# Two tick streams, half weight pieces and groups of 128, 128, 256, 256 and 256 tokens in an attention and expert-retrieval block

**Trace summary.** The page is one execution under the profiler, slowest core; times in us unless marked ns, Lnnn a source line. Parts: engine busy times, 40 slices in busy tenths (PEclk is TensorE's granted clock), DMA queues, the critical chain, the costliest instruction groups (busy, mean ns, idle before and its releaser), DMA issues.

```text
span 3746.0 us, 29138 instructions
## 1 busy us (share of the span) xinstructions
PE 2493.0 (67%) x9744; PEld 1119.8 (30%) x9744; DVE 2010.4 (54%) x4900; ACT 568.6 (15%) x1179; POOL 2237.7 (60%) x2076
## 2 busy tenths in 40 slices
PE   7888447688676567988776567997876653333334
PEld 5543214343222234444222134444322220000000
DVE  0102994464348963754448973674334995445440
ACT  1221010133011010433101110343201100000000
POOL 1000477675567775764666775685466767777774
PEclk9689778887888788987887778897787875566655
DMA  6224799998999999996999999998799999999997
GB/s 220 75 85 168 254 361 394 389 395 305 382 384 399 403 387 390 388 347 244 373 397 395 402 379 406 371 354 320 275 364 405 403 329 379 408 408 409 407 405 259
DMA packets 447734, 1294.16 MB, mean 345 GB/s; under 512 B 81040, under 2 KB 95384, under 8 KB 447456
## 3 DMA queue, kind: packets, MB, share of 16 engines
q0 software_dynamic: 295712, 1077.31, 74.6%
q1 hardware_dynamic: 151872, 214.99, 16.1%
HBM read 1274.03 MB, written 21.26 MB: 346 GB/s over the span
## 4 chain that ended last, share of the span: by engine, by line
PE 30%; DMA 25%; POOL 24%; issue 11%; DVE 8%; ACT 2%; SPq 0%; POOLq 0%; ACTq 0%; DVEq 0%
POOL v_rows L609 13%; POOL u_rows L599 11%; DMA v_rows<-in_peer_v,index_turned 10%; PE front L655 10%; DMA w_ring<-in_w_in 7%; PE sums L888 7%; DVE u_rows L1333 3%; DMA v_dram<-v_stage 2%; PE front L764 2%; PE front L696 2%; DMA wts_dram<-expert_wts 2%; PE front L724 2%; PE front L707 2%; PE front L644 2%; PE front L740 2%
## 5 line engine op out<-in xcount | busy, mean ns | idle before, releaser
L1333 DVE CUSTOM_DVE_ANT_0 u_rows<-u_rows,h 128x1024 f32<-128x1024 f32 x1024 | 1244.2, 1220 | 830.9 <-DMA u_rows<-in_peer_u,index_all 830.7
L609 POOL DMA_INDIRECT v_rows<-in_peer_v,index_turned x1024 | 1130.8, 1104 | 753.7 <-PE sums L888 474.4
L599 POOL DMA_INDIRECT u_rows<-in_peer_u,index_all x1024 | 1097.2, 1072 | 713.6 <-DVE index_all L1273 341.2
L888 PE MATMUL sums<-v_rows,expert_wts_spread 128*32 128x512 f32 x4096 | 721.0, 839 | 796.3 <-DMA v_rows<-in_peer_v,index_turned 796.0
L655 PE MATMUL front<-w_ring,hT 128*128 128x512 f32 x1280 | 622.4, 640 | 135.3 <-DMA w_ring<-in_w_in 135.3
L888 PEld LDWEIGHTS sums<-v_rows,expert_wts_spread 128*32 128x32 f32 x4096 | 133.1, 136 | 1261.4 <-DMA v_rows<-in_peer_v,index_turned 845.2
L655 PEld LDWEIGHTS front<-w_ring,hT 128*128 128x128 f32 x1280 | 255.8, 207 | 510.0 <-issue 364.3
L644 PE MATMUL front<-hT,w_ring 128*128 128x256 f32 x1024 | 235.1, 390 | 12.4 <-DMA w_ring<-in_w_in 9.5
L644 PEld LDWEIGHTS front<-hT,w_ring 128*128 128x128 f32 x1024 | 197.9, 195 | 64.3 <-issue 26.4
L907 ACT ACT_TABLE_LOAD x75 | 96.2, 1283 | 434.2 <-DVE dots L1333 170.0
L1171 DVE CUSTOM_DVE_ANT_0 ca_prob<-front,ca_bias 128x640 f32<-128x640 f32 (+4 forms) x64 | 42.1, 658 | 187.2 <-PE front L740 119.4
(11 more groups left out here) (121 smaller groups left out, 2083.2 us busy)
## 6 DMA issues: line engine op xcount, KB each, us to landing
w_ring<-in_w_in SPq DMA_DIRECT2D x40, 2048.0 KB, 19.0
w_ring<-in_peer_w_query SPq DMA_DIRECT2D x16, 2048.0 KB, 19.3
w_ring<-in_w_out SPq DMA_DIRECT2D x8, 2048.0 KB, 19.0
u_rows<-in_peer_u,index_all POOLq DMA_INDIRECT x1024, 8.5
v_rows<-in_peer_v,index_turned POOLq DMA_INDIRECT x1024
ca_bias<-bias_dram SPq DMA_DIRECT2D x32, 320.0 KB, 6.2
w_ring<-in_w_sb_proj SPq DMA_DIRECT2D x8, 1024.0 KB, 11.9
w_ring<-in_w_ca_proj SPq DMA_DIRECT2D x8, 1024.0 KB, 17.4
```

What stands on the lines that cost most here:

```text
L599: pool.indirect_dma_start(u_rows[:, n % RU, :], None, expert_u[0], bass.IndirectOffsetOnAxis(idx[:, chunk, n % GE:n % GE + 1], 0)).then_in ...
L609: pool.indirect_dma_start(v_rows[:, n % RV, :], None, expert_v[0], bass.IndirectOffsetOnAxis(idx4[:, chunk, j, at:at + 1], 0)).then_inc(v_ ...
L888: mm = nc.tensor.matmul(sums[j * GE:(j + 1) * GE, a, :], wx[:, chunk % 2, at, j, :], v_rows[:, m % RV, a * HALF:(a + 1) * HALF], start=fir ...
L1333: nc.vector.tensor_tensor_reduce(row, row, h2[:, b % (2 * GB), :], 1.0, 0.0, ALU.mult, ALU.add, dots[:, c % 2, n % GE:n % GE + 1]).then_in ...
```

**Starting point.**

| | value |
| --- | --- |
| time, median of 3 runs (range) | 3731.13 us (3713.32 to 3739.5) |
| the profiled execution's own time | 3747.7 us |
| its span in the trace | 3746.0 us |
| granted TensorE clock, mean | 0.785 |
| PE (TensorE matmul) busy | 2493.0 us, 67% |
| DVE (VectorE) busy | 2010.4 us, 54% |
| POOL (GpSimd) busy | 2237.7 us, 60% |
| moved by DMA | 1294.16 MB, mean 345 GB/s |
| of it by the gathers' queue q0 | 1077.31 MB |
| of it by q1 (weights, keys, values, inputs) | 214.99 MB |

**Task.**

```python
h = rmsnorm(x, norm_mix)                       # x: (1024, 1024)
q_sb, k_sb, v_sb, q_ca, k_ca, v_ca, gate_sb, gate_ca = split(h @ w_in)   # 6 x 512, 2 x 1024 columns
o_sb = stick_breaking_attention(q_sb, k_sb, v_sb)      # causal over all earlier tokens
o_ca = chunked_rel_attention(q_ca, k_ca, v_ca, bias)   # own chunk of 64 and 8 earlier chunks
m = sigmoid(gate_sb) * (o_sb @ w_sb_proj) + sigmoid(gate_ca) * (o_ca @ w_ca_proj)
x = x + m @ w_out
h2 = rmsnorm(x, norm_ffn)
# retrieval, for each token: 8 heads, 16 experts of 16384 each
q = (h2 @ w_query).reshape(8, 2, 128); scores = q . sub_keys       # (8, 2, 128)
top16 of each side, the 16 x 16 sums, top16 of those -> expert_idx (8, 16), g = softmax(best)
a = gelu(expert_u[expert_idx] . h2)
x = x + sum(g * a * expert_v[expert_idx])
y = rmsnorm(x, norm_final)
```

**Patch.** The groups have 1, 1, 2, 2 and 2 blocks of 128 tokens instead of 2, 2, 2 and 2. Weights are loaded in halves of 1024 KB into four slots; in the head projections of every group but the first, slots 0 and 1 are used, and in the search slots 2 and 3. The front yields two streams: `project(gi + 1)` runs beside `search(gi)` on every engine. Query weights are no longer pieces of the common sequence; `h2T` has a place of its own (over `oT`), the search buffers lie in the upper part of the arena, and the search uses PSUM banks 4 and 5. Ticks are given costs by stage, and the plan sets their pace so that each group's first list stands 4 slots ahead of its first gather. In the chunk attention, turning and values come one step of three ticks or less later. The numbers of bytes gathered and of slots stay as they are.

```diff
-GB = 2
-T = GB * P
-GROUPS = range(NB // GB)
+GROUPS = [(0, 1), (1, 1), (2, 2), (4, 2), (6, 2)]
+NG = len(GROUPS)
+GB = max(nb for b0, nb in GROUPS)
...
-PIECES = 20
-WO, WQ = 14, 16
+GATE, WO, PIECES = 6, 14, 16
+SLOTS = 4
+HC = NC // 2
...
+def ring_plan():
+    uses = [[] for _ in range(SLOTS)]
+    for gi in range(NG):
+        for i in range(GATE):
+            for e in range(2):
+                uses[(2 * i + e) % SLOTS if gi == 0 else e].append((gi, i, e))
+        n = 0
+        for i in range(GATE, WO):
+            for e in range(1 if is_branch(i) else 2):
+                uses[n % SLOTS].append((gi, i, e))
+                n += 1
+        for i in range(WO, PIECES):
+            for e in range(2):
+                uses[e].append((gi, i, e))
+        for g in range(QG):
+            for e in range(2):
+                uses[2 + e].append((gi, PIECES + g, e))
...
+def stage_costs(gi):
+    wide = blocks(gi) == GB
+    unit = 0.9 if wide else 0.5
+    return [unit] * sb_ticks(gi) + [0.65] * ca_ticks(gi) + [unit] * (merge_ticks(gi) + x_ticks(gi))
...
 def tick_plan():
...
+    before = p_ticks(0) + len(stage_costs(0)) + PIECE_AT + SEARCH_PIECES + 1
...
+        costs += [0.66] * q_ticks(gi)
+        if gi + 1 < NG:
+            costs += stage_costs(gi + 1)
...
+    due = [(upto[listed[gi, 0] + 1], P * first_block(gi) - 4) for gi in range(1, NG)]
...
+def in_order(project, attend, search):
+    yield from project(0)
+    for gi in range(NG):
+        yield from attend(gi)
+        beside = project(gi + 1) if gi + 1 < NG else None
+        passed, ticks = 0, q_ticks(gi)
+        for t, _ in enumerate(search(gi)):
+            while beside and passed < p_ticks(gi + 1) * (t + 1) // ticks:
+                next(beside)
+                passed += 1
+            yield
...
-        ring = sb("w_ring", [P, 2, NC, HALF])
+        ring = sb("w_ring", [P, SLOTS, HC, HALF])
...
-                if k >= 2:
-                    sp.wait_ge(unit_full, 2 * (k - 1))
+                slot, n, before = RING[gi, i, e]
+                if before is not None:
+                    g, k, half = before
+                    if k >= PIECES:
+                        sp.wait_ge(q_full, QG * first_block(g) + blocks(g) * (k - PIECES + 1))
+                    elif half == 0 and not is_branch(k):
+                        sp.wait_ge(half_used, halves_used(g, k))
+                    else:
+                        sp.wait_ge(unit_full, unit_count(g, k, units_of(g, k) - 1))
...
-                sp.dma_start(dst, src).then_inc(w_loaded[k % 2], 16)
+                sp.dma_start(ring[:, slot, :, :], src[:, HC * e:HC * (e + 1), :]).then_inc(w_loaded[slot], 16)
...
-                    if t % CA_EVERY == 0 and 0 <= n - 1 < CA_STEPS:
+                    if t % CA_EVERY == 1 and 0 <= n - 1 < ca_steps(gi):
                         ca_turn(gi, n - 1)
-                    if t % CA_EVERY == 2 and 0 <= n - 1 < CA_STEPS:
-                        ca_values(gi, n - 1)
+                    if t % CA_EVERY == 1 and 0 <= n - 2 < ca_steps(gi):
+                        ca_values(gi, n - 2)
```

More of the change, by code:

```diff
@@ L56, with first_block, blocks, place @@
 NSEARCH = PICK + 10
-PIECES = 20
-UNITS = 2 * PIECES
-WO, WQ = 14, 16
-QUARTERS = 4
+GATE, WO, PIECES = 6, 14, 16
+SLOTS = 4
+HC = NC // 2
 P_UNITS_AT = 6
-P_TICKS = P_UNITS_AT + 6 * 8 + 2
 SB_ZSLOTS = 5
 SB_WSLOTS = 3
-CA_STEPS = 4 * PAIRS
 CA_EVERY = 3
[L68 to L71, removed]
 Q_EVERY = 20
 PIECE_AT = 10
-Q_TICKS = Q_EVERY * QG * GB + PIECE_AT
+def first_block(gi):
+    return GROUPS[gi][0]
+def blocks(gi):
+    return GROUPS[gi][1]
+def place(b):
+    for gi, (b0, nb) in enumerate(GROUPS):
+        if b0 <= b < b0 + nb:
+            return gi, b - b0
+    raise ValueError(b)
+def loads_of(gi, i):
+    return sum(blocks(g) > i for g in range(gi + 1))
+def is_branch(i):
+    return GATE <= i < WO and i % 2 == 1
+def by_dve(i):
+    return is_branch(i) or i >= WO
+def units_of(gi, i):
+    return 2 if i in (0, 1, 3, 4) else blocks(gi)
+def unit_index(gi, i, u):
+    return sum(units_of(gi, n) for n in range(i)) + u
+def units_before(gi):
+    return sum(unit_index(g, PIECES, 0) for g in range(gi))
+def unit_count(gi, i, u):
+    return units_before(gi) + unit_index(gi, i, u) + 1
+def taken_count(gi, i, u):
+    dve = by_dve(i)
+    return sum(units_of(g, n) for g in range(gi) for n in range(PIECES) if by_dve(n) == dve) + sum(units_of(gi, n) for n in range(i) if by_dve(n) == dve) + u + 1
+def unit_before_in_bank(gi, i, u):
+    order = [(g, n, v) for g in range(gi + 1) for n in range(PIECES) for v in range(units_of(g, n))]
+    at = order.index((gi, i, u))
+    return order[at - 2] if at >= 2 else None
+def halves_used(gi, i):
+    return sum(1 for g in range(gi + 1) for n in range(PIECES) if not is_branch(n) and (g < gi or n <= i))
 def sb_pair_steps(gi):
-    return 2 * (GB * gi + GB)
+    return 2 * (first_block(gi) + blocks(gi))
 def sb_steps(gi):
@@ L86, in sb_before @@
     return sum(sb_steps(g) for g in range(gi))
[L89 to L93, removed]
 def sb_step(gi, n):
     pair, r = divmod(n, sb_pair_steps(gi))
-    j = GB * gi + 1 - r // 2
-    return pair, r % 2, j, P if j == GB * gi + 1 else 0
+    j = first_block(gi) + blocks(gi) - 1 - r // 2
+    return pair, r % 2, j, max(0, j - first_block(gi)) * P
@@ new lines, in sb_adds_before, with ca_steps, ca_before, piece_ticks @@
+def sb_adds_before(gi, n):
+    groups = sum(sb_steps(g) - 2 * PAIRS for g in range(gi))
+    return groups + sum(sb_step(gi, k)[2] > 0 for k in range(n))
+def ca_steps(gi):
+    return PAIRS * blocks(gi) * 2
+def ca_before(gi):
+    return PAIRS * 2 * first_block(gi)
+def piece_ticks(gi, i):
+    return 2 * units_of(gi, i) if is_branch(i) else 4 * units_of(gi, i)
+def piece_at(gi, i):
+    first = 0 if i < GATE else GATE if i < WO else WO
+    return (P_UNITS_AT if i < GATE else 0) + sum(piece_ticks(gi, n) for n in range(first, i))
@@ L103, in sb_ticks, with unit_done, p_ticks @@
+def unit_done(gi, i, u):
+    return piece_at(gi, i) + (0 if is_branch(i) else 2 * units_of(gi, i)) + 2 * u + 2
+def p_ticks(gi):
+    return piece_at(gi, GATE - 1) + piece_ticks(gi, GATE - 1) + 2
 def sb_ticks(gi):
     return sb_steps(gi) + 7
[L107 to L122, removed]
@@ L125, in stages, with ca_ticks @@
[L125 to L136, removed]
-def unit_number(b, g):
-    return QG * GB * (b // GB) + GB * g + b % GB
-def tick_plan():
[L147 to L163, removed]
+def ca_ticks(gi):
+    return CA_EVERY * (ca_steps(gi) - 1) + 10
@@ new lines, with released_at, loads_at @@
+RING = ring_plan()
+def released_at(gi, i, e):
+    if i >= PIECES:
+        return gi, "search", Q_EVERY * (blocks(gi) * (i - PIECES + 1) - 1) + 4
+    stage = "project" if i < GATE else "merge" if i < WO else "add"
+    if e == 0 and not is_branch(i):
+        return gi, stage, piece_at(gi, i) + 2 * units_of(gi, i)
+    return gi, stage, unit_done(gi, i, units_of(gi, i) - 1)
+def loads_at():
+    found = {}
+    for use in sorted(RING):
+        before = RING[use][2]
+        if before is not None:
+            found.setdefault(released_at(*before), []).append(use)
+    return found
@@ new lines @@
+LOADS = loads_at()
+def stage_costs(gi):
+    wide = blocks(gi) == GB
+    unit = 0.9 if wide else 0.5
+    return [unit] * sb_ticks(gi) + [0.65] * ca_ticks(gi) + [unit] * (merge_ticks(gi) + x_ticks(gi))
+def tick_plan():
+    before = p_ticks(0) + len(stage_costs(0)) + PIECE_AT + SEARCH_PIECES + 1
+    costs, listed = [0.0] * (p_ticks(0) + len(stage_costs(0))), {}
+    for gi in range(NG):
+        for m in range(QG * blocks(gi)):
+            listed[gi, m] = len(costs) + Q_EVERY * m + PIECE_AT + SEARCH_PIECES
+        costs += [0.66] * q_ticks(gi)
+        if gi + 1 < NG:
+            costs += stage_costs(gi + 1)
+    upto = [0.0]
+    for t, cost in enumerate(costs):
+        upto.append(upto[-1] + (cost if t >= before else 0.0))
+    due = [(upto[listed[gi, 0] + 1], P * first_block(gi) - 4) for gi in range(1, NG)]
+    at, c0, k0 = [-1] * before, 0.0, 0.0
+    while due:
+        pace, cost, k = min(((k - k0) / (cost - c0), cost, k) for cost, k in due)
+        for t in range(len(at), len(costs)):
+            if upto[t + 1] > cost and cost < due[-1][0]:
+                break
+            at.append(int(k0 + (upto[t + 1] - c0) * pace))
+        due = [point for point in due if point[0] > cost]
+        c0, k0 = cost, k
+    for (gi, m), t in listed.items():
+        b, g = first_block(gi) + m % blocks(gi), m // blocks(gi)
+        assert at[min(t, len(at) - 1)] < max(GE * (QG * b + g) - 2, 0), (gi, m, at[t], b, g)
@@ L164, in tick_plan @@
     counts = [0] * (NSLOT + LAG + 17)
[L165 to L168, removed]
+    for k in at[before:]:
+        counts[k] += 1
+    return before, counts
 def merge(front, retrieve):
@@ L427, in store_k @@
             def store_k(gi, att, u):
[L428 to L437, removed]
@@ L439, in sp_front @@
[L439 to L450 removed]
```

(121 more changed lines are left out.)

653 lines of the change are left out of this document (329 added, 324 removed).

**Estimate beforehand.** The prediction took the gathers of expert rows to bound the kernel from the first index list on. Its sum was 3731 - 150 (start) + 103 (bytes) - 60 (rate) = 3624, so about 3625 us, range 3530 to 3715.

**Outcome.** The edit saved 2.7% of the run time.

The changed kernel takes 3629.38 us (median of 4 runs, 3620.63 to 3631.62) against 3728.6 us for the kernel before: a ratio of 0.9732, 95% interval 0.9694 to 0.9771, faster by 2.7%. The profiled execution took 3620.63 us, with a span of 3618.7 us.

What follows compares the result with a forecast made beforehand.

Steps and rivals of the forecast that it cites:

- the first two terms: Start and bytes: gathers beginning 150 us sooner, against 103 us for loading the weights a fifth time; net -47 us.
- the third: DMA rate: half pieces in four slots and a projection beside the search give back 60 us.
- The earlier start: Before the first gathers: with 128 tokens, GpSimd's wait for the first list falls from 341.2 to about 190 us, gaining 150.
- The bytes: Weight loads: five groups instead of four add about 41 MB, 103 us at 398 GB/s.
- the strongest way to the other side: First 252 slots: two fronts crowd the gathers, losing 100 us; with dips staying, 3784 us; chance of slower 0.10.
- The rate: Merge stages: dips to 299 and 306 GB/s lose 37 and 46 us, milder ones elsewhere; 60 us come back.

**Why the prediction was right in the time and wrong in its terms.**

The prediction was 3625 us, and 3629.38 us were measured. It came from three terms: the gathers start 150 us sooner, a fifth load of the weights costs 41 MB or 103 us, and 60 us of dips in the DMA rate come back because half pieces let the weight loads run ahead and a projection beside the search spreads the work. Two errors in these terms, each of more than 120 us, cancelled: the first two terms together were forecast at -47 us and came to about +86, and the third was forecast at -60 us and what it covers came, with gains that it did not cover, to about -186. That the number was right is luck.

**The main cause of the outcome.** The gain of 2.7% is 5.0% from the projection that runs beside the search, the later turning in the chunk attention and the half pieces with what belongs to them, all of which keep the gathers running in the groups of 256 tokens, less 2.3% that the small groups cost. Undone one after the other, in this order only, against the kernel before:

| of the change, kept | ratio | step |
| --- | --- | --- |
| half pieces in four slots, search's own banks and buffers, the plan's new pace | 0.9919 | -0.8% |
| and the later turning in the chunk attention | 0.9738 | -1.8% |
| and the new costs in the plan | 0.9735 | 0.0% |
| and the projection beside the search | 0.9501 | -2.3% |
| and groups of 128, 128, 256, 256, 256 (the whole change) | 0.9732 | +2.3% |

With all of it but the small groups, the kernel took 3554.18 us where the kernel before took 3747.67. The 95% intervals of the ratios are 0.3 to 0.7 points to either side.

**The earlier start: right, and given back.** GpSimd's wait for the first list was forecast to fall from 341.2 us to about 190, and fell to 188.6. But the first 128 slots then took 526 us instead of 378, so that both kernels reach slot 128 at the same time (755 and 758 us). The small groups bring 134 us of the earlier start: with four groups and all else of the change, the first dot product comes at 363 us, against 229 in the kernel after and 380 in the kernel before.

**The bytes: right in size; the crowding, put at nothing, was the step that failed.** 41 MB were forecast and 41.4 MB came. Start and bytes were summed to a net gain of 47 us, but the small groups cost 2.3 to 2.4%, some 86 us of 3730, with one stream as with two. Between the profiled executions with and without them, the first dot product comes 134 us sooner, the first 128 slots take 163 us more (526 against 363), the next 640 slots 38 us more (2083 against 2045), and the end 4 us more. Bringing only a quarter of the second group's weights, 28.3 MB less, ended the first 128 slots 64 us sooner; at the prediction's own 398 GB/s that would be 71 us, so the bytes were not priced too low. The whole fifth load would be 85 us at that ratio, an estimate, which leaves about 78 of the 163 us, and the 38 us behind them, for which the sum had no term.

What the traces show there is TensorE's queue. It has to pass most of the second group's front and all projections of the third in those 128 slots, and waits 111 us in them for weight loads, against 21 us with groups of 256 alone and 56 us with the quarter loads. The sums that free the gathers' rows stand behind these waits: GpSimd waits 122 us for them, against 22 and 92 us, and the DMA engines are at 0.90, 330 GB/s. The prediction named just this crowding as the strongest way to the other side and put 100 us on it; it was real, and only the gain elsewhere hid it. How it splits between the order of TensorE's queue and the latency of loads was not tested.

**The rate: right in direction, wrong in place and size.** The prediction gave 60 us back and put the dips (299 GB/s from 1600 to 1750 us, 306 from 2500 to 2700) on the merge stages, where it had TensorE wait 133.1 us for gate weights. Of those, about 89 us lie in the merge stages and 45 before the values of the head projections. The trace of the kernel before shows, for the end of the chunk attention and for the merge stage behind it, at the first dip and at the second:

```profile
1690.00:1770.00 80.00, 66.84 (x288) 38.83 (x287) 32.63 (x70) 25.54 (x46) 32.32 (x33) 0.72 0.67 234
...
1770.00:1860.00 90.00, 71.15 (x228) 27.23 (x226) 35.74 (x58) 11.47 (x16) 55.60 (x50) 0.89 0.98 367
...
2543.00:2661.00 118.00, 92.16 (x392) 55.05 (x392) 47.42 (x104) 40.21 (x71) 48.13 (x49) 0.65 0.73 272
2661.00:2795.00 134.00, 103.83 (x333) 40.38 (x330) 49.54 (x80) 13.46 (x18) 78.20 (x73) 0.87 0.94 352
```

The merge stages ran at 367 and 352 GB/s; the dips were the chunk attention, at 234 and 272. In the kernel after, the chunk attention of the same blocks (4 and 5) runs without one:

```profile
1610.00:1700.00 90.00, 67.38 (x382) 37.91 (x383) 50.90 (x109) 37.37 (x66) 65.89 (x62) 0.87 1.03 406
```

The 60 us were for the half pieces and the projection beside the search. Half pieces, search banks and buffers and the plan's pace together are worth 0.8%, about 30 us, and the projection beside the search 2.3%: some 117 us, about twice the term. The later turning, which the prediction did not count at all, is worth another 1.8%. Together that is 5.0% or 186 us.

With the half pieces and the old turning, in four groups and one stream, a piece landed in 11.7 us instead of 19.0, and TensorE waited 86.8 us for the loads of `w_in` instead of 144.8. The Trainium skill, Perfetto Trace Analysis, DMA Optimizations, says that splitting transfers may let some start sooner; these two numbers agree, while no run shows what the splitting alone is worth in time.

With the second stream, in four groups, TensorE's waits for ScalarE's copy of the query fell from 82.6 to 27.8 us and GpSimd's for the sums from 395.5 to 312.7 us. The two stages do load different engines: in the kernel before, TensorE is busy 70.80 us and VectorE 5.49 of the first 94 us, in the projections, while VectorE is busy 108.45 us and TensorE 49.19 of the 110 us from 380 us on, in the search. The Trainium skill, Perfetto Trace Analysis, Optimization Strategy, says that interleaving regimes whose most-contended engines differ may improve performance; the 2.3 to 2.4% agree.

The later turning shortened one chunk attention from 110 to 78 us. Of the 32 us, about 23 are TensorE's busy time, at a granted clock of 0.93 instead of 0.69, and the rest its waits. GpSimd's wait for the sums fell there from 49.3 to 15.3 us, and the rate rose from 270 to 388 GB/s.

My first explanation of what the half pieces and the turning left, that the plan's costs had starved the chunk attention of slots, fell as well: with the old costs put back, in four groups and one stream, the kernel took 3640.39 us, ratio 0.9738, against 0.9735 with the new ones.

**What to carry to other kernels.**

Where one engine's queue carries both a latency chain and the work that frees another engine's buffers, repeated waits of up to 2 us in the chain hold up the stream behind it: put the dependent step one round later, so that its input is there when its turn comes. Then read busy time as well as waits, since here the same matmuls also took less time each. Before a dip in a rate is given a cause, lay the stage's own instructions over it; a neighbouring stage's waits are easily taken for it. And an earlier start is worth only what the next stretch can keep: measure the time at a fixed point of the work (here slot 128), not the time of the first item, and judge the parts of a bundled change one by one, since a good total can hide a part that costs.

**What the runs showed of the hardware.**

Three things were not expected. The first is seen in this stretch of the kernel after:

```profile
3076.00:3528.00 452.00, 157.39 (x704) 26.68 (x704) 221.01 (x358) 6.67 (x12) 342.24 (x346) 0.54 1.02 406
```

- The gathers of 512 KB hold 406 GB/s for 452 us there, when next to nothing else is moved. The Trainium skill, DMA: Bandwidth & Descriptors, section Where 436 GB/s comes from, has about 358 GB/s as the limit of the memory side for one core, which is 716 GB/s shared by two, and 435 GB/s for the fabric. This kernel runs on one core alone; the measurement passes the first and stays below the second, and it decides.
- 28.3 MB fewer of weights were worth 64 us in a stretch that ran at 330 GB/s with a DMA share of 0.90, below the 406 GB/s above. TensorE's waits for weight loads fell there from 111 to 56 us; whether the bytes or the sooner landing did it is open.
- The granted TensorE clock, whose two levels are 1.2 and 2.4 GHz, averaged 0.69 of the upper one in the chunk attention with the old turning, and 0.93 with the later turning, where the waits for the turned probabilities were 8.7 instead of 19.1 us. The same 64x512 matmul took 947 and 701 ns.
